# Waits carried by the operations, a later first norm, and two buffers in a norm of a two-layer decoder trunk

### Which function is being tuned?

```python
for layer in range(DEPTH):
    sh1, sc1, g1, sh2, sc2, g2 = ada_modulation(c, ada_w[layer], ada_b[layer])
    h = rmsnorm(x, norm_mix_g[layer]) * (1.0 + sc1) + sh1
    if layer % 2 == 0:      # short gated convolution, and a gated linear recurrence
        p = jnp.einsum('bsd,de->bse', h, w_in0[j])
        a_b, a_c, a_h, b_q, b_f, b_i, b_g = jnp.split(p, IN0_SPLITS, axis=-1)
        y_a = short_conv_mixer(a_b, a_c, a_h, conv_w[j], conv_b[j])
        y_b = hgrn2_mixer(b_q, b_f, b_i, b_g, lower_bounds[layer], hg_gain[j])
        y = jnp.einsum('bse,ed->bsd', jnp.concatenate([y_a, y_b], axis=-1), w_out0[j])
    else:                   # gMLP: gelu, layernorm, causal mixing of 128 positions
        z = jax.nn.gelu(jnp.einsum('bsd,de->bse', h, w_in1[j]) + b_in1[j])
        y = spatial_gating_mixer(z, gm_ln_g[j], gm_ln_b[j], gm_ws[j], gm_bs[j])
        y = jnp.einsum('bse,ed->bsd', y, w_out1[j])
    x = x + g1 * y
    h = rmsnorm(x, norm_ffn_g[layer]) * (1.0 + sc2) + sh2
    hid = jnp.square(jax.nn.relu(jnp.einsum('bsd,df->bsf', h, w_ff1[layer])))
    x = x + g2 * jnp.einsum('bsf,fd->bsd', hid, w_ff2[layer])
return rmsnorm(x, final_g)
```

### What was edited?

`Eng`, the helper that records waits, holds the last wait of an operation back and fastens it to the operation itself (`on`), on VectorE and ScalarE only; of several waits, the others go into earlier wait instructions, two in one. Some 25 waits that others cover are left out. In the last tile of each mixer the squares, sums and rows of the next feed-forward's first norm, and the feed-forward groups that stood there, move back. In feed-forward 1 the product of the norm alternates between two buffers (`ftm`); for that, `giv` moves to another place.

```diff
-    def __init__(self, e):
+    def __init__(self, e, own=False):
...
+            if not self.own:
+                self.e.wait_ge(sem, value)
+            elif self.held is None:
+                self.held = (sem, value)
+            elif self.before is None:
+                self.before = self.e.wait_ge(*self.held)
+                self.held = (sem, value)
+            else:
+                self.before.wait_op(*self.held, "sem-ge")
+                self.before = None
+                self.held = (sem, value)
+
+    def on(self, operation):
+        if self.held is not None:
+            operation.wait_op(*self.held, "sem-ge")
+        self.held = self.before = None
+        return operation
...
-        giv = view(190.25 * KB, [128, TT], F32)
+        giv = view(199.25 * KB, [128, TT], F32)
...
...
-                if last:
-                    norm_sum(1, 0, fqb)
-                    ff1(0, 0, 0, 0)
-                    ff1(0, 0, 0, 1)
                 Tr(u + 2)
...
                 X(u + 2, 1)
+                if last:
+                    norm_sum(1, 0, fqb)
                 Tr(u + 3)
...
-                    ff1(0, 0, 0, 8)
-                    ff1(0, 0, 0, 9)
+                    ff1(0, 0, 0, 0)
+                    ff1(0, 0, 0, 1)
                 conv(H, u + 6)
...
-            ff1(0, 0, 0, 11)
+            for fl in range(4, 12):
+                ff1(0, 0, 0, fl)
...
...
-                    if k == 5 and t == NT - 1:
-                        norm_sum(3, 0, fqb)
                 if t + 1 < NT:
                     mU(t + 1, 0)
-                else:
-                    ff1(1, 0, 0, 0)
                 for c in range(8):
                     mO(t, c)
+                    if c == 3 and t == NT - 1:
+                        norm_sum(3, 0, fqb)
...
...
-            w = Eng(e)
+            w = Eng(e, own=True)
...
-                return e.activation(out=out, in_=in_, func=func, bias=bias, scale=scale)
+                return w.on(e.activation(out=out, in_=in_, func=func, bias=bias, scale=scale))
...
-                norm_h(2 * l + 1, t, c, fh[:, c, :], ftm[:, 0 if l else c % 2, :])
+                norm_h(2 * l + 1, t, c, fh[:, c, :], ftm[:, c % 2, :])
...
                 e0(u + 2)
-                if last:
-                    for c in range(8):
-                        fsq(0, 0, c)
                 silu(u + 2)
...
                 squares(1, 4)
                 if last:
-                    relu(0, 0, 0, 2)
+                    for c in range(8):
+                        fsq(0, 0, c)
                 iln(u + 1)
...
+                osq_(u + 2)
                 if last:
-                    relu(0, 0, 0, 3)
-                    relu(0, 0, 0, 4)
-                osq_(u + 2)
+                    norm_ln(nid(1, 0), finv)
+                    for c in range(4):
+                        f_norm_h(0, 0, c)
...
-                    if t == NT - 1:
-                        if k < 4:
-                            w.wait_ge(mu_ps, 56)
-                            fsq(1, 0, 2 * k)
-                            fsq(1, 0, 2 * k + 1)
-                        if k == 5:
-                            norm_ln(nid(3, 0), finv)
-                        if k >= 6:
-                            for c in range(4 * (k - 6), 4 * (k - 6) + 4):
-                                f_norm_h(1, 0, c)
...
+            for c in range(8):
+                fsq(1, 0, c)
+            norm_ln(nid(3, 0), finv)
+            for c in range(8):
+                f_norm_h(1, 0, c)
...
...
-            w = Eng(e)
+            w = Eng(e, own=True)
...
             def ftm_(l, t, c):
                 n = nid(2 * l + 1, t)
                 w.wait_ge(*f_in.at["fx", l, t, c // 2])
-                if l:
-                    w.wait_ge(h_a, 8 * n + c)
-                norm_tm(n, c, ftm[:, 0 if l else c % 2, :], xas[l][t % 2][:, c, :], finv)
+                norm_tm(n, c, ftm[:, c % 2, :], xas[l][t % 2][:, c, :], finv)
...
-            for c in range(8):
-                mout(NT - 1, c)
+            for c in range(1, 8):
+                if c % 2:
+                    mout(NT - 1, c // 2)
+                fsum(1, 0, c)
+            for c in range(8):
+                ftm_(1, 0, c)
+                if c % 2:
+                    mout(NT - 1, 4 + c // 2)
```

More of the change, by code:

```diff
@@ L53 @@
 class Eng:
-    def __init__(self, e):
+    def __init__(self, e, own=False):
         self.e = e
+        self.own = own
         self.seen = {}
+        self.held = None
+        self.before = None
     def wait_ge(self, sem, value):
@@ L62, in wait_ge @@
             self.seen[id(sem)] = value
-            self.e.wait_ge(sem, value)
+            if not self.own:
[7 more added lines that the diff above has]
+                self.before.wait_op(*self.held, "sem-ge")
+                self.before = None
+                self.held = (sem, value)
[4 more added lines that the diff above has]
+        return operation
 class Banks:
@@ L882, in pe_program @@
                 Qp(u + 3)
-                if last:
-                    ff1(0, 0, 0, 2)
                 X(u + 1, 1)
                 U(u + 2)
-                if last:
-                    ff1(0, 0, 0, 3)
-                else:
+                if nt:
                     F(u + 4)
@@ L901, in pe_program @@
                     Gt(u + 5)
-                if last:
-                    ff1(0, 0, 0, 5)
                 X(u + 2, 0)
                 X(u + 2, 1)
+                if last:
+                    norm_sum(1, 0, fqb)
                 Tr(u + 3)
@@ L908, in pe_program @@
                 conv(C, u + 6)
-                if last:
-                    ff1(0, 0, 0, 6)
                 Z(u + 2)
@@ L933, in pe_program @@
                 else:
-                    ff1(0, 0, 0, 10)
+                    ff1(0, 0, 0, 2)
                 X(u + 3, 1)
                 conv(B, u + 6)
+                if last:
+                    ff1(0, 0, 0, 3)
                 Z(u + 3)
@@ L1302, in act_program @@
                 sb1(u + 1)
-                if last:
-                    norm_ln(nid(1, 0), finv)
-                    for c in range(8):
-                        f_norm_h(0, 0, c)
                 kd(u + 2)
@@ L1314, in act_program @@
                 conv(zh, u + 6)
-                if last:
-                    relu(0, 0, 0, 0)
-                    relu(0, 0, 0, 1)
                 squares(0, 1)
@@ L1342, in act_program @@
                     e4(u + 4)
-                if last:
-                    relu(0, 0, 0, 5)
                 iln(u + 2)
@@ L1356, in act_program @@
                 if last:
-                    relu(0, 0, 0, 6)
+                    for c in range(4, 8):
+                        f_norm_h(0, 0, c)
                 sb1(u + 3)
@@ L1364, in act_program @@
                 if last:
-                    relu(0, 0, 0, 7)
+                    relu(0, 0, 0, 0)
+                    relu(0, 0, 0, 1)
                 sb2(u + 3)
@@ L1370, in act_program @@
                 if last:
-                    relu(0, 0, 0, 8)
-                    relu(0, 0, 0, 9)
+                    relu(0, 0, 0, 2)
                 osq_(u + 3)
+                if last:
+                    relu(0, 0, 0, 3)
                 if nt:
@@ L1376, in act_program @@
                     ek(u + 5)
-                if last:
-                    relu(0, 0, 0, 10)
                 iln(u + 3)
@@ L1412, in act_program @@
                 for fl in range(16):
-                    if t or fl > 10:
+                    if t or fl > 3:
                         relu(0, t, 0, fl)
@@ L1544, in dve_program @@
         def dve_program(e):
[L1545 removed]
+            w = Eng(e, own=True)
             def tt(out, in0, in1, op):
[L1548 removed]
+                return w.on(e.tensor_tensor(out=out, in0=in0, in1=in1, op=op))
             def stt(out, in0, scalar, in1, op0, op1):
[L1551 removed]
+                return w.on(e.scalar_tensor_tensor(out=out, in0=in0, scalar=scalar, in1=in1, op0=op0, op1=op1))
             def ts(out, in0, s1, s2, op0, op1):
                 if s2 is None:
[L1555 to L1556 removed]
+                    return w.on(e.tensor_scalar(out=out, in0=in0, scalar1=s1, scalar2=None, op0=op0))
+                return w.on(e.tensor_scalar(out=out, in0=in0, scalar1=s1, scalar2=s2, op0=op0, op1=op1))
             def norm_tm(n, c, out, x, inv):
@@ L1565, in dve_program @@
             w.wait_ge(*c_in.at["consts"])
[L1566 to L1569, removed]
+            w.on(e.tensor_copy(out=identb[:], in_=ident))
+            w.on(e.memset(epsc[:], EPS))
+            w.on(e.memset(ones128[:], 1.0 / 128))
+            w.on(e.memset(onesD[:], 1.0 / D)).then_inc(const_v, 1)
             for t in range(2):
                 w.wait_ge(tr_ps, t + 1)
-                e.tensor_copy(out=vcol[:, t * 128:(t + 1) * 128], in_=ps[:, where["vcol", t], 0:128]).then_inc(vcol_v, 1)
-            e.memset(hal[:], 0.0)
-            e.memset(Sc[:], 0.0)
```

(55 more changed lines are left out.)

39 lines of the change are left out of this document (3 added, 36 removed).

### Where does the old version spend its time?

The page is one execution under the profiler, slowest core; times in us unless marked ns, Lnnn a source line. Parts: engine busy times, 40 slices in busy tenths (PEclk is TensorE's granted clock), DMA queues, the critical chain, the costliest instruction groups (busy, mean ns, idle before and its releaser), DMA issues.

```text
span 3136.0 us, 43060 instructions; the slowest of 8 cores (3120.4 to 3136.0 us)
## 1 busy us (share of the span) xinstructions
PE 2797.0 (89%) x14229; PEld 1280.3 (41%) x14229; DVE 1428.4 (46%) x2609; ACT 1276.2 (41%) x2022; POOL 80.2 (3%) x99
## 2 busy tenths in 40 slices
PE   3788989993999999999999788885999999999998
PEld 1334444441444444444444333442444444444443
DVE  2657777764333233223324766663233343343343
ACT  3567777764232223223224555533224223233232
POOL 1000000000000000000000000000000000000000
PEclk9899999996999999999999999997999999999999
DMA  9644444338842232223076345557310110110100
GB/s 178 113 113 121 111 113 121 107 80 149 144 100 48 41 74 68 27 68 75 14 135 161 114 128 162 154 138 150 75 54 1 54 54 1 54 54 1 55 27 28
DMA packets 171161, 271.82 MB, mean 87 GB/s; under 512 B 11072, under 2 KB 84544, under 8 KB 170944
## 3 DMA queue, kind: packets, MB, share of 16 engines
q1 hardware_dynamic: 86480, 194.61, 18.7%
q0 software_dynamic: 84464, 74.45, 16.7%
HBM read 276.37 MB, written 67.11 MB: 110 GB/s over the span
## 4 chain that ended last, share of the span: by engine, by line
PE 69%; DVE 8%; ACT 8%; issue 7%; DMA 6%; SPq 1%; DVEq 1%; ACTq 0%; POOLq 0%
PE ps L607 69%; DVE sb_arena L1548 4%; ACT sb_arena L1063 3%; DVE sb_arena L1551 3%; ACT sb_arena L1062 3%; DMA sb_arena<-xs 2%; DMA sb_arena<-ada_w 2%; ACT L1060 1%; DMA xs<-sb_arena 1%; DMA sb_arena<-x 1%; DMA sb_arena<-w_in 1%; DVEq L63 0%; DVE sb_arena L2079 0%; DVE sb_arena L1656 0%; SPq L417 0%
## 5 line engine op out<-in xcount | busy, mean ns | idle before, releaser
L607 PE MATMUL ps<-sb_arena 128*128 128x512 bf16 (+3 forms) x13185 | 2748.5, 370 | 236.5 <-ACT sb_arena L1063 92.2
L607 PEld LDWEIGHTS ps<-sb_arena 128*128 128x128 bf16 (+1 forms) x13185 | 1234.3, 99 | 1712.3 <-issue 355.7
L1548 DVE TENSOR_TENSOR sb_arena<-sb_arena 128x512 bf16<-128x512 bf16 (+4 forms) x1266 | 685.7, 555 | 1013.2 <-ACT sb_arena L1062 909.1
L1062 ACT ACTIVATE sb_arena<-ps 128x512 bf16<-128x512 f32 (+1 forms) x705 | 412.1, 597 | 1125.2 <-PE ps L607 1062.4
L1062 ACT ACTIVATE sb_arena<-sb_arena 128x512 f32<-128x512 f32 (+5 forms) x721 | 385.2, 563 | 366.5 <-DVE sb_arena L1548 127.7
L1551 DVE SCALAR_TENSOR_TENSOR sb_arena<-ps,sb_modc,sb_arena 128x512 f32<-128x512 f32 x384 | 284.8, 748 | 424.8 <-PE ps L607 422.6
L1063 ACT ACTIVATE sb_arena<-sb_arena,sb_modc,sb_s1c 128x512 bf16<-128x512 f32 x256 | 201.1, 812 | 160.8 <-DVE sb_arena L1548 148.5
L1060 ACT ACT_TABLE_LOAD x114 | 146.3, 1283 | 72.0 <-PE ps L607 40.7
L1548 DVE TENSOR_TENSOR sb_arena<-ps,sb_arena 128x512 f32<-128x512 f32 (+1 forms) x128 | 87.4, 685 | 52.1 <-PE ps L607 52.0
L1551 DVE SCALAR_TENSOR_TENSOR sb_arena<-sb_arena,ps 128x128 f32<-128x128 f32 x256 | 87.9, 343 | 37.7 <-PE ps L607 22.9
L1551 DVE SCALAR_TENSOR_TENSOR sb_arena<-sb_arena,sb_vcol 128x512 f32<-128x512 f32 x128 | 94.8, 745 | 12.6 <-ACT sb_arena L1063 9.3
(11 more groups left out here) (42 smaller groups left out, 220.0 us busy)
## 6 DMA issues: line engine op xcount, KB each, us to landing
sb_arena<-x SPq DMA_DIRECT2D x160, 256.0 KB, 4.8
sb_arena<-xs SPq DMA_DIRECT2D x160, 256.0 KB, 3.6
sb_arena<-xs SPq DMA_DIRECT2D x72, 512.0 KB, 6.2
xs<-sb_arena SPq DMA_DIRECT2D x128, 256.0 KB, 3.4
sb_arena<-w_ff POOLq DMA_DIRECT2D x32, 1024.0 KB, 22.6
sb_arena<-ada_w POOLq DMA_DIRECT2D x48, 512.0 KB, 5.8
xs<-sb_arena SPq DMA_DIRECT2D x32, 512.0 KB, 2.8
out<-sb_arena SPq DMA_DIRECT2D x32, 512.0 KB, 2.7
```

What stands on the lines that cost most here:

```text
L607: return e.matmul(out, lhsT, rhs, start=start, stop=stop, skip_group_check=skip)
L1062: return e.activation(out=out, in_=in_, func=func, scale=scale)
L1548: return e.tensor_tensor(out=out, in0=in0, in1=in1, op=op)
```

### How fast was the old version?

| | before |
|---|---|
| median time of 3 runs | 3143.07 us (3136.42 to 3170.39) |
| profiled execution, time | 3137.55 us |
| profiled execution, span of the slowest core | 3136.0 us |
| TensorE matmul busy | 2797.0 us (89%) |
| VectorE busy | 1428.4 us (46%), 2609 instructions |
| ScalarE busy | 1276.2 us (41%), 2022 instructions |
| chain that ended last, by engine | TensorE 69%, VectorE 8%, ScalarE 8%, issue 7%, DMA 6% |

### What was expected?

The prediction took the kernel as bound by TensorE, busy for 89% of the span. Its terms summed to 92 us off 3143, so 3051 us; it predicted 3050 us, with a range of 3005 to 3100 us.

### What happened to the run time?

Run time went down by 3.4%.

The changed kernel takes 3039.17 us (median of 4 runs, 3036.63 to 3052.39), the kernel before 3142.39 us in the same company. The ratio is 0.9663, with a 95% interval of 0.9599 to 0.9727: about 106 us less (0.0337 of 3142), between 86 and 126 us. The forecast was 3050 us, with a range of 3005 to 3100 us. In some executions the cores of one die or of both ran at a lower granted clock and took longer; the times and ratios here leave these out, which makes two intervals further down wide.

A forecast was written before the change was run, and what follows sets the result against it.

The forecast's parts named there:

- the two mixers: Both mixers, waits carried by the operations: fewer instructions on VectorE and ScalarE, 20 us gained out of 124 us of "issue".
- the way into feed-forward 0: First stage change, last tile of the first mixer: remaining rows run during the residual's load, 15 us gained.
- the way into feed-forward 1: Stage change before the second feed-forward: output groups move into the load's shadow, norm gets the second buffer, 27 us gained.
- the tile boundaries of feed-forward 1: Seven boundaries of the second feed-forward: two buffers overlap VectorE and ScalarE, some 3 us each; 30 us taken of 52.
- the drop of the clock: After boundaries in the second feed-forward, first matmuls run at half clock, some 2 us more each; perhaps this goes.
- the eight output groups: Before the second feed-forward: these matmul groups move into the shadow of the residual's load, 14 us.
- the mixer's remaining rows would run during the load: Stage changes: with the norm's squares put behind them, the mixer's remaining rows run while the residual loads.
- eight groups of matmuls that no longer fill: First stage change: eight feed-forward groups lose their place as filling, 64 matmuls at 0.213 us, 14 us given back.
- The prediction's case to the other side: Both stage changes: norm's chain, some 26 us, uncovered, 14 us filling lost, no other gain: about 3205 us; slower chance 0.03.

### Why was the prediction right?

The sum was right: 92 us off were forecast, 3050 us, and about 106 us came, 3039 us (ratio 0.9663, 0.9599 to 0.9727). By place, too, it was near: the two mixers were forecast to gain 20 us, the way into feed-forward 0 15, the way into feed-forward 1 27 and the tile boundaries of feed-forward 1 30; the profiled executions show 15, 8, 29 and 35 us, and 5 more in feed-forward 0. By cause it was not, and that the sum came out is in part luck: carried waits gave 21 to 34 us more than was counted, and the second buffer and the order ahead of feed-forward 0 less.

The main cause is that the last wait of an operation goes into the operation. The kernel before with the change of the waits alone took 3087.9 us, 54 us less (ratio 0.9828, 0.9807 to 0.9848): half of the whole. The changed kernel with separate waits took 41 us more in its profiled execution. It is the carrying (with the pairing of earlier waits, which no run parts from it), not the leaving out of covered waits: with those left out and nothing carried, the two mixers took 709.6 and 404.2 us, as before (706.9 and 403.0), and with carried waits 693.2 and 393.3 us. What shrinks is the time from the end of a result to the start of the operation that waited for it. Behind the norm's sum it was 0.10 us with a separate wait and 0.04 us with a carried one. In mixer 1 the median, over the operations whose wait the trace puts down to another engine, went from 0.108 to 0.038 us from TensorE to VectorE, from 0.171 to 0.101 us from ScalarE to VectorE, and from 0.094 to 0.034 us from VectorE to ScalarE; in the changed kernel with separate waits it was 0.107, 0.171 and 0.094 us again. The Trainium skill, "Perfetto Trace Analysis", section Per-engine timelines, says that an operation of VectorE or ScalarE goes with its wait into a hardware wait queue and leaves the sequencer free to decode the next one, while an instruction of the sequencer alone holds it until its semaphores are satisfied. The trace agrees with 0.04 and 0.10 us; it does not show the queue itself.

Of this term the size failed, and the place. "Issue" in the chain was 124 us of the first 900 us, and the prediction took only a small part of it for separate waits: 20 us, in the two mixers, for fewer instructions. In the mixers that was near (13.7 and 9.7 us with the waits alone), but the number of instructions is not what did it: some 745 covered waits left out gained nothing there. In two tiles of mixer 0 carried waits took "issue" from 27 to 9 us of the chain. Another 4.6 us came in feed-forward 0, where nothing was counted, and another 20 us on the ways into the two feed-forwards and at the boundaries of the second, where the prediction had counted only buffers and order.

The second buffer was forecast at 30 us at the boundaries of feed-forward 1. In tiles 1 to 7 it gave 16.3 us alone, and taking it out of the changed kernel cost 22.0 us there. Over the whole kernel it was 25 us alone (ratio 0.9919, 0.9897 to 0.9942) and 37 us by its removal; the rest lies on the way into feed-forward 1, where the prediction had counted it in another term. The mechanism was right: two rows of the norm fell from 4.61 to 3.53 us with it, where 3.8 had been estimated, and to 3.40 with carried waits too. TensorE's wait at a boundary fell from 5.08 to 1.04 us with the buffer and separate waits, to 3.66 with one buffer and carried waits, to 0.26 with both. The forecast that the drop of the clock would perhaps go came true, but only with both: the two parts together gained 34.6 us in tiles 1 to 7 of feed-forward 1, more than 16.3 for the buffer alone and 12.5 for the waits alone.

The new order ahead of feed-forward 1 was forecast at 27 us with the buffer in it. The stretch became 29.0 us shorter, but the order's own share is 15 us (176.5 us with the norm put back, 161.6 without): what the prediction had counted for the eight output groups, 14 us. On that stretch 11 to 15 us hang on the second buffer and 5 on carried waits; they overlap, so that the three exceed 29.

The new order ahead of feed-forward 0 was forecast at 15 us (29 gained, 14 given back) and gave 5 to 8 us. The step that failed is that the mixer's remaining rows would run during the load. ScalarE works in order and the squares stand in front of the remaining rows' later operations, so it stopped again for the same load: 14.1 us in all, 9.4 at its longest, where it had been 24.0 and 20.9. TensorE's longest wait was 18.4 us, where it was 32.9, and 31.6 with the old order in the changed kernel. Against that last run the longest wait is 13 us shorter, but TensorE's idle time over the whole stretch only 9 us (45.2 to 36.2), and its matmuls took 3 us more. The 14 us for eight groups of matmuls that no longer fill were not measured as such; by the diff seven groups move behind the mixer's matmuls, some 12 us at 0.213 us each matmul, for the eighth stood there before.

The prediction's case to the other side adds up to 3209 us (3143, twice 26, and 14), not 3205, which changes nothing.

What stays open: mixer 0 scatters by some 20 us from core to core and execution to execution, with waits for loads of `x` among its waits, so the share of carried waits there (8 to 14 us) is not known better than that.

### What carries over to other kernels?

Where engines hand small operations to one another, the length of each hand-over counts: put the wait into the operation and read "issue" in the chain as a price to be tested. Leaving out waits that are satisfied anyway gave nothing in the two mixers here. A single buffer between two engines that take turns makes their times add; a second one was worth the most here where, with the shorter hand-overs, it brought a wait of TensorE to nearly zero (0.26 us), since the clock was then kept too. Work that is to cover a load must stand ahead of the operation that waits for the load, on every engine: where ScalarE's squares stood in front of part of that work, the new order gave 5 to 8 us, and where they stood behind all of it, 15 us. There TensorE still stopped for 19.8 us in front of the norm's sum, with half of the output groups behind that sum.

### What was not expected of the hardware?

TensorE's granted clock fell at boundaries with short waits as well. In the changed kernel with separate waits, TensorE waited 0.91 and, a few matmuls later, 2.06 us; at the end of the second wait (2620.5 us) the clock fell to the lower level (1.2 GHz), and it was there while matmuls ran without a break (0.52 over a window with TensorE busy for 2.00 of 2.00 us). Order in time on TensorE, and windows of 2 us (length, busy time of PE, PEld, DVE, ACT and POOL; granted clock; DMA share and GB/s):

```profile
2614.86 3.61 PE L627 MATMUL ps<-sb_arena 128*128 128x512 bf16 x15 [0.91 <-ACT sb_arena L1069]
2620.54 0.58 PE L627 MATMUL ps<-sb_arena,sb_onesD 128*128 128x512 bf16 x1 [2.06 <-DVE sb_arena L1524]
```

```profile
2618.00:2620.00 2.00, 0.48 (x3) 0.00 (x0) 1.18 (x3) 1.03 (x3) 0.00 (x0) 1.00 0.00 0
2620.00:2622.00 2.00, 1.46 (x4) 0.65 (x5) 1.10 (x3) 0.57 (x2) 0.00 (x0) 0.62 0.00 0
2622.00:2624.00 2.00, 2.00 (x6) 0.68 (x5) 0.00 (x0) 0.00 (x0) 0.00 (x0) 0.52 0.00 0
```

One tile earlier on the same core, with waits of 1.04 and 2.06 us, it had not fallen. Over the 8 cores it fell in this kernel at 31 of 56 boundaries (7 on each core), with the second buffer alone at 42, and before or with one buffer at all 56. With waits of 0.26 and 1.73 us at the same two places the changed kernel kept the full clock, at every boundary of every core; the second of them:

```profile
2364.67 0.38 PE L627 MATMUL ps<-sb_arena,sb_onesD 128*128 128x512 bf16 x1 [1.73 <-DVE sb_arena L1524]
```

Five tiles of feed-forward 1 show the price, before and changed, in the same columns:

```profile
2419.10:3013.00 593.90, 566.43 (x2570) 253.68 (x2569) 225.11 (x390) 185.36 (x300) 0.00 (x0) 0.98 0.10 36
```

```profile
2363.10:2929.20 566.10, 556.29 (x2570) 251.07 (x2570) 223.60 (x391) 182.26 (x300) 0.00 (x0) 1.00 0.10 38
```

Of 27.8 us less, 17.7 are idle time of TensorE (27.5 to 9.8) and 10.1 are the same matmuls in less busy time, as the half clock of the earlier trace rows (ten matmuls in 3.88 us) is gone: 2 us per boundary, beside 3.5 us of waiting.
